# Layer 1's output projection with seven block products for the first two column blocks, and residual reloads spread over three gate/up pairs

### What does this kernel compute?

```python
def _swiglu(h, w_gate, w_up, w_down):
    return (jax.nn.silu(h @ w_gate) * (h @ w_up)) @ w_down

def reference(...):
    for i in range(DEPTH):
        h = _rms_norm(x, mix_norm[i])
        ...
        x = x + jnp.concatenate([mix_out, mem_out], axis=-1) @ w_out   # 2048 x 2048
        x = x + _swiglu(_rms_norm(x, ffn_norm[i]), w_gate[i], w_up[i], w_down[i])
    return _rms_norm(x, final_norm)
```

### What does the change do?

Layer 1's output projection is reordered. Column block 2 is computed first, plainly, for tiles 4 to 7. Column blocks 0 and 1 are then computed for all tiles, two tiles at a time, by seven products of eight matmuls on sums of weight blocks (`wo_sum`) and of activation blocks (`wo_forms`), with every product's bank added to `xs` at once. Block 2 of tiles 0 to 3 and block 3 follow plainly. In the feed-forward of both layers the six reloads at step 38 are split: three are issued there, and one each behind the products of steps 38, 39 and 40; `e6` and `e7` move behind the first two products of step 38, the weight sums of step 39 behind `e7`, and the weight loads of down-projection step 3 wait for the fourth unit of the second group.

```diff
--- before.py
+++ after.py
@@ -1797,8 +1797,8 @@
             def load(key):
                 o_ = base + ("B11", "B21", "B12", "B22").index(key) * w_
                 b_ = BS[n, key]
-                want((n, key), b_, 0, w_, {"B22": [(1, "B12")], "B21": [(1, "B22")]}.get(key, []) if n == 1 else [], lambda: pooldma(lambda q: q.dma_start(out=b_.ap, in_=wd[layer][:, o_:o_ + w_]),
-                                                              [kreg("uin3")] if n == 1 else [], [b_.r()],
+                want((n, key), b_, 0, w_, {"B22": [(1, "B12")], "B21": [(1, "B22")]}.get(key, []) if n == 1 else [("U", 1, 3)] if n == 3 else [], lambda: pooldma(lambda q: q.dma_start(out=b_.ap, in_=wd[layer][:, o_:o_ + w_]),
+                                                              [kreg("uin3")] if n in (1, 3) else [], [b_.r()],
                                                               f"b{key}", G * 0.135,
                                                               after=[P.slotlast["bB12"]] if n == 1 and key in ("B22", "B21") else []))
 
@@ -1876,6 +1876,9 @@
         for t in range(2, 8):
             spdma(lambda q, t=t: q.dma_start(out=xpk[:, (t - 2) * DM:(t - 1) * DM], in_=xs[t * DM:(t + 1) * DM]), [xs.r(t * DM, (t + 1) * DM)],
                   [kreg("xpk%d" % t)], f"xp{t}", 1.05)
+        def reload(t, after=()):
+            spdma(lambda q: q.dma_start(out=xs[t * DM:(t + 1) * DM], in_=xpk[:, (t - 2) * DM:(t - 1) * DM]), [kreg("xpk%d" % t)],
+                  [xs.r(t * DM, (t + 1) * DM)], f"xs{t}", 1.05, after=after)
         load_upto(-1)
         tsum(0)
         for p in range(NFF):
@@ -1884,11 +1887,10 @@
                     pair(p // 2, p == L2B - 2)
                 continue
             if p == L2B:
-                subs(p // 2 - 1, "e6 e7")
-                for t in range(2, 8):
-                    spdma(lambda q, t=t: q.dma_start(out=xs[t * DM:(t + 1) * DM], in_=xpk[:, (t - 2) * DM:(t - 1) * DM]), [kreg("xpk%d" % t)],
-                          [xs.r(t * DM, (t + 1) * DM)], f"xs{t}", 1.05)
-            if p + 1 < NFF and p != 1 and p + 1 != L2A:
+                sn_i[0], up_i[0] = len(snap) - 1, len(upb) - 1
+                for t in (2, 6, 3):
+                    reload(t)
+            if p + 1 < NFF and p != 1 and p + 1 != L2A and p != L2B:
                 tsum(p + 1)
             if p == 0:
                 first = {q: steps(q) for q in range(3)}
@@ -1931,8 +1933,14 @@
                     unit_want(0, tp)
             if p == NFF - 2:
                 break
-            for f in todo:
+            for i, f in enumerate(todo):
                 f()
+                if p == L2B and i < 2:
+                    subs(p // 2 - 1, ("e6", "e7")[i])
+                    if i:
+                        tsum(p + 1)
+            if p in (L2B, L2B + 1, L2B + 2):
+                reload((4, 7, 5)[p - L2B], [P.slotlast[f"h{p % 4}"]])
             load_upto(p)
             if p == NFF - 6 or p == NFF - 3:
                 retire(("fr", rslot(p)))
@@ -2281,10 +2289,10 @@
         if pc + 2 < 6:
             wu[pc + 2] = R.load(w1[6 + pc + 2], True, at=(120, 112)[pc % 2])
 
-    def oproj(t, j, ws):
+    def oproj(t, j, ws, h0=1):
         b = nextbank(OUTB)
         for hf in range(2):
-            hh = 1 - hf
+            hh = (h0 + hf) % 2
             pe([(lambda t_, k=k, hh=hh, hf=hf: t_.matmul(bank(b), G1[t * 2048 + (hh * 8 + k) * 128:t * 2048 + (hh * 8 + k) * 128 + 128],
                                                          ws[hh][k * 512:(k + 1) * 512], start=(hf == 0 and k == 0), stop=(hf == 1 and k == 7)))
                 for k in range(8)], [ws[hh].r(), G1.r(t * 2048 + hh * 1024, t * 2048 + hh * 1024 + 1024)], [PB(b)], 512)
@@ -2292,10 +2300,63 @@
 
     early = {}
     wj = {}
-    last = [(t, 2) for t in (0, 4, 1, 5)] + [(0, 3), (4, 3), (2, 2), (1, 3), (3, 2), (5, 3), (6, 2), (7, 2)] + [(t, 3) for t in (2, 3, 6, 7)]
-    for t, j in [(t, j) for j in range(2) for t in range(8)] + last:
-        for l in {(0, 0): (0, 1), (0, 1): (2,), (0, 2): (3,)}.get((t, j), ()):
-            wj[l] = [R.load(wo1[l * 2 + h], True, at=((120, 184), (32, 40), (120, 112), (32, 40))[l][h]) for h in (1, 0)][::-1]
+    wj[2] = [R.load(wo1[4 + h], True, at=(184, 120)[h]) for h in range(2)]
+    for t in range(4, 8):
+        oproj(t, 2, wj[2], 0)
+    WO = {k: R.load(wo1[l], True, at=at) for k, l, at in (("B11", 0, 0), ("B12", 2, 136), ("B22", 3, 40), ("B21", 1, 32))}
+    WO.update({k: sb("o1" + k, at * KB, 8 * KB, F16) for k, at in (("T1", 8), ("T2", 112), ("T4", 128))})
+
+    def wo_sum(x, y_, o_):
+        x, y_, o_ = WO[x], WO[y_], WO[o_]
+        for i in range(4):
+            sl = slice(i * 1024, (i + 1) * 1024)
+            dve(lambda v, sl=sl: v.tensor_tensor(out=o_[sl], in0=x[sl], in1=y_[sl], op=ALU.subtract),
+                [x.r(sl.start, sl.stop), y_.r(sl.start, sl.stop)], [o_.r(sl.start, sl.stop)], 1024, 2)
+
+    def wo_forms(t0, t1, at):
+        f_ = sb(f"o1f{t0}", at * KB, 8 * KB, F16)
+        g = [[t * 2048 + kh * 1024 for kh in range(2)] for t in (t0, t1)]
+        G = lambda h, kh: (G1[g[h][kh]:g[h][kh] + 1024], G1.r(g[h][kh], g[h][kh] + 1024))
+        F = lambda i: (f_[i * 1024:(i + 1) * 1024], f_.r(i * 1024, (i + 1) * 1024))
+        for o_, x, y_, op in ((F(0), G(1, 0), G(1, 1), ALU.add), (F(1), F(0), G(0, 0), ALU.subtract), (F(3), G(0, 0), G(1, 0), ALU.subtract),
+                              (F(2), G(0, 1), F(1), ALU.subtract)):
+            dve(lambda v, o_=o_, x=x, y_=y_, op=op: v.tensor_tensor(out=o_[0], in0=x[0], in1=y_[0], op=op), [x[1], y_[1]], [o_[1]], 1024, 2)
+        return {"S0": F(0), "S1": F(1), "S2": F(2), "S3": F(3), "A00": G(0, 0), "A10": G(0, 1), "A11": G(1, 1)}
+
+    def wo_prod(b, a_, key, first, last_):
+        w = WO[key]
+        pe([(lambda t_, k=k: t_.matmul(bank(b), a_[0][:, k * 128:k * 128 + 128], w[k * 512:(k + 1) * 512], start=(first and k == 0),
+                                       stop=(last_ and k == 7), skip_group_check=True)) for k in range(8)], [w.r(), a_[1]], [PB(b)], 512)
+
+    wo_sum("B12", "B11", "T1")
+    wo_pairs = [((0, 1), 16, (0, 1, 2)), ((2, 3), 24, (3, 4, 5)), ((4, 5), 144, (0, 1, 2)), ((6, 7), 16, (3, 4, 5))]
+    fm = {}
+
+    def wo_step(i, q):
+        (p_, _, bks), (bi, a_, key, first, last_, dt, j) = wo_pairs[q], WO_STEPS[i]
+        wo_prod(bks[bi], fm[q][a_], key, first, last_)
+        add_x(bks[bi], p_[dt], j)
+    WO_STEPS = ((0, "A00", "B11", True, False, 0, 0), (0, "S1", "T2", False, False, 1, 0), (2, "S3", "B12", True, False, 1, 1),
+                (0, "S0", "T1", False, False, 1, 1), (1, "A10", "B21", True, True, 0, 0), (2, "A11", "T4", False, True, 1, 0),
+                (0, "S2", "B22", False, True, 0, 1))
+    wo_sum("B22", "T1", "T2")
+    fm[0] = wo_forms(*wo_pairs[0][0], wo_pairs[0][1])
+    fm[1] = wo_forms(*wo_pairs[1][0], wo_pairs[1][1])
+    wo_sum("B22", "B12", "B12")
+    wo_sum("B21", "T2", "T4")
+    for si in range(2):
+        for i in range(7):
+            for q in (2 * si, 2 * si + 1):
+                wo_step(i, q)
+            if si == 0 and i == 2:
+                fm[2] = wo_forms(*wo_pairs[2][0], wo_pairs[2][1])
+        if si == 0:
+            fm[3] = wo_forms(*wo_pairs[3][0], wo_pairs[3][1])
+    for t in range(4, 8):
+        early[t] = add_eps([sq_part(t, junkA, 0, 1536)])
+    wj[3] = [R.load(wo1[6 + h], True, at=(112, 32)[h]) for h in range(2)]
+    last = [(t, j) for t in range(4) for t, j in ((t, 2), (t, 3), (t + 4, 3))]
+    for t, j in last:
         oproj(t, j, wj[j])
         if j == 2:
             early[t] = add_eps([sq_part(t, junkA, 0, 1536)])
```

### What did one profiled run look like?

One profiled execution on the slowest core, in us unless ns is written; L12 is line 12 of the kernel. 1 busy time (PEld: TensorE's weight loads), 2 busy tenths in 40 slices (PEclk: granted clock), 3 DMA queues, 4 the chain that ended last, 5 costly groups with the idle time before them and its releaser, 6 DMA issues.

```text
span 2506.3 us, 40237 instructions; the slowest of 8 cores (2487.9 to 2506.3 us)
## 1 busy us (share of the span) xinstructions
PE 2422.6 (97%) x14445; PEld 1350.4 (54%) x14487; DVE 1680.6 (67%) x2874; ACT 939.5 (37%) x1717; POOL 159.5 (6%) x248
## 2 busy tenths in 40 slices
PE   6999999989999999899999999999999999999998
PEld 3455545544566666544444764445666666444443
DVE  3882256657788888556766766338788888466567
ACT  4651256664444444320004444134444444210014
POOL 2000000000000000000000000000000000000003
PEclk9999999999999999999999999999999999999999
DMA  9978735484665566877652443627555566877454
GB/s 165 177 157 151 145 68 121 91 213 135 127 124 108 111 123 127 192 170 147 135 140 40 77 95 68 115 71 169 117 114 111 114 127 123 207 159 162 100 133 151
DMA packets 110498, 324.47 MB, mean 129 GB/s; under 512 B 8800, under 2 KB 59360, under 8 KB 92768
## 3 DMA queue, kind: packets, MB, share of 16 engines
q0 software_dynamic: 45760, 218.40, 49.8%
q1 hardware_dynamic: 64544, 103.50, 12.4%
HBM read 488.09 MB, written 48.89 MB: 214 GB/s over the span
## 4 chain that ended last, share of the span: by engine, by line
PE 85%; DMA 7%; DVE 3%; issue 3%; ACT 2%; POOL 0%; DVEq 0%; ACTq 0%; POOLq 0%; SPq 0%
PE psall L1845 20%; PE psall L1609 16%; PE psall L1660 13%; PE psall L1459 7%; PE psall L870 6%; PE psall L2288 4%; DMA units<-wgu 4%; PE psall L2194 4%; PE psall L785 3%; PE psall L2034 3%; PE psall L717 2%; PE psall L736 2%; DMA stg<-xT 2%; PE psall L1351 1%; DMA ring<-wo 1%
## 5 line engine op out<-in xcount | busy, mean ns | idle before, releaser
L1252 DVE TENSOR_TENSOR xs<-psall,xs 128x512 f32<-128x512 f32 x360 | 244.6, 688 | 237.8 <-PE psall L1845 152.2
L1845 PE MATMUL psall<-b_B,units 128*128 128x512 f16 x1408 | 314.7, 379 | 3.8 <-DMA units<-hid 3.0
L1845 PE MATMUL psall<-b_T,units 128*128 128x512 f16 x1056 | 238.5, 380 | 0.4 <-DVE xs L1252 0.4
L1845 PEld LDWEIGHTS psall<-b_B,units 128*128 128x128 f16 x1408 | 137.4, 98 | 169.7 <-issue 5.9
L1845 PEld LDWEIGHTS psall<-b_T,units 128*128 128x128 f16 x1056 | 103.4, 98 | 125.8 <-issue 3.5
L1860 ACT COPY psall<-psall 128x512 f32<-128x512 f32 x40 | 22.8, 571 | 391.8 <-PE psall L1845 374.7
L1650 ACT COPY snaps<-psall 128x512 f32<-128x512 f32 x204 | 119.4, 586 | 130.2 <-PE psall L1660 103.4
L1660 PE MATMUL psall<-Sq,t2p 128*128 128x512 f16 x544 | 128.5, 379 | 0.0
L1660 PE MATMUL psall<-Sq,t0p 128*128 128x512 f16 x544 | 128.5, 379 | 0.0
L1660 PE MATMUL psall<-Sq,units 128*128 128x512 f16 x544 | 128.5, 379 | 0.0
L1609 PE MATMUL psall<-hTq,units 128*128 128x256 f16 x816 | 117.1, 273 | 0.0
(11 more groups left out here) (330 smaller groups left out, 4727.7 us busy)
## 6 DMA issues: line engine op xcount, KB each, us to landing
units<-wgu POOLq DMA_DIRECT2D x88, 1024.0 KB, 9.7
ring<-w POOLq DMA_DIRECT2D x40, 1024.0 KB, 9.1
b_B<-wd POOLq DMA_DIRECT2D x32, 896.0 KB, 9.8
hid<-fs SPq DMA_DIRECT2D x88, 256.0 KB, 4.0
b_B<-wd POOLq DMA_DIRECT2D x16, 1024.0 KB, 11.3
units<-hid SPq DMA_DIRECT2D x16, 896.0 KB, 6.8
ring<-wo POOLq DMA_DIRECT2D x12, 1024.0 KB, 10.1
xpk<-xs SPq DMA_DIRECT2D x12, 1024.0 KB, 6.5
```

The lines of the kernel that those rows point to most:

```text
L1252: dve(lambda v: v.tensor_tensor(out=xa, in0=bank(b), in1=xa, op=ALU.add), [PB(b), xr], [xr], 512)
L1845: pe([(lambda t, k=k: t.matmul(bank(b), f(u, k), w[k * 512:(k + 1) * 512], start=(first and k == 0), stop=(last and k == hG - 1), skip_gro ...
```

### How long did it take before?

| | |
|---|---|
| time, median of 3 runs | 2516.87 us (2513.41 to 2518.69) |
| the profiled execution: time, span of its slowest core (2) | 2507.86 us, 2506.3 us |
| spans of cores 0 to 7 | 2503.7, 2488.7, 2506.3, 2487.9, 2491.1, 2505.4, 2505.6, 2490.3 us |
| TensorE busy in the span | 2422.6 us (97%) |
| VectorE, ScalarE busy | 1680.6 us (67%), 939.5 us (37%) |
| granted TensorE clock from 2140 to 2200 us, core 2 and core 3 | 0.94 and 1.00 |
| 1 MB output-projection weight load, issue to landing | 10.1 us (median of 12) |

### Did it help?

Change in run time: -0.35%.

The kernel takes 2509.87 us after the change (median of six runs) against 2516.53 us before, measured side by side; the ratio is 0.9965, with a 95% interval from 0.9948 to 0.9982. In two of the six executions the cores of one die ran at a lower granted clock and took longer (2554.95 and 2960.35 us); the ratio leaves them out, and without them the median is 2507.15 us. The profiled execution spans 2503.3 us on its slowest core, now core 1; the eight spans are 2485.5, 2503.3, 2483.3, 2495.5, 2486.9, 2500.6, 2497.5 and 2487.6 us.

A forecast was written before the change was run, and what follows sets the result against it. The prediction took TensorE to set the end where the change acts. From 2516.9 us it subtracted 6 us for the projection and 7 us for the reloads, about 2504 us, with 2494 to 2513 in eight of ten cases.

The forecast's parts named there:

- first term: Layer 1's output projection: 32 fewer matmuls save 7.0 us on every core, less at most 1 us waiting: minus 6 us.
- The count: Blocks 0 and 1 of layer 1's output projection need 224 matmuls in place of 256: 7.0 us less on every core.
- at most 1 us of waiting: Layer 1's output projection: VectorE's sums come while block 2 of four tiles, 64 matmuls or 14 us, runs first.
- The prediction's rival: Layer 1's output projection: four 1 MB weight blocks land serially, TensorE waits 13 us, 2523 us; slower overall had 0.09.
- forecast minus 7 us: Feed-forward reloads, slower cores only: three reloads moved back remove some 7 us of TensorE's 10.9 us cost and later lower clock.
- The mechanism: Feed-forward reloads: VectorE stands 12.6 us before a gate/up load sharing DMA engines, ScalarE behind it, TensorE 7.3 us behind ScalarE.
- The floor: Whole kernel: cores 1, 3, 4 and 7, 15 us shorter, bound what the reload gain on the slower cores can reach.

### Why was the prediction right on the time and wrong on its first term?

**The main cause.** The kernel is 0.35% faster (ratio 0.9965, 0.9948 to 0.9982; medians 2509.9 against 2516.5 us, forecast 2504) for two reasons, both in the feed-forward. The reloads of the residual tiles no longer crowd out gate/up weight loads (7.4 us in the mean of the cores, 12.5 between the longest stretches), and a wait in layer 1's down projection, which the prediction did not look at, is gone (this projection became 5.1 us shorter in the mean). The projection with fewer products takes 4.1 us longer in the mean. With the feed-forward part alone the ratio to before was 0.9955 (0.991 to 0.9999), with the projection part alone 1.0036 (0.9987 to 1.0085). That the time fell inside the forecast range is luck in part: a projection that came out 10 us worse than forecast stood against a gain that was not forecast and reloads that gave more.

**The projection: forecast minus 6 us, measured plus 0.6 to plus 7.6 by core.** The count was right: 32 matmuls fewer, 7.0 us. The step that failed is "at most 1 us of waiting". It set 30 us of new VectorE work against 68 us in which VectorE waited over the whole stretch, and 14 us of plain products ahead of the first sums; it did not add up what VectorE has to do within those 14 us, nor what the next stage needs. From the last gated piece to the first second-level product took 167.5 to 167.7 us on every core before, and 168.1 to 175.2 us after (171.6 in the mean). It failed in two places, both seen in the trace.

1. VectorE's own work ahead of the first sums. TensorE waited 3.3 to 3.9 us on every core for a sum of weight blocks. Behind the last gate VectorE had forms, bank additions and sums for 15.8 us (core 0, from 1585.2 to 1601.0 us), and TensorE ran out of other work at 1597.9. The prediction's rival, that the four weight blocks land one after another and hold TensorE for 13 us, did not happen: the loads did become slow, but VectorE waited 1.3 us for them on the slowest core, at most 0.5 on the others, and not at all on four. With two more tiles of plain work ahead, 6.9 us, the wait for the sum was gone. On the slowest core 16 matmuls behind the wait then took 2.8 us more.
2. The places in memory, which the prediction did not look at. The plain kernel held block 3's weights where nothing else was wanted, and released the gate/up places early; the first gate/up load went out some 90 us before the projection's end. The changed one keeps weights and a sum in those places to the end, the first load goes out some 10 us before it, and the feed-forward starts with 2 to 7 us of waiting for weights. Block 3's weights and one sum moved away, and block 2 done a little sooner, took these waits away.

What stands behind them is a third limit, which held the projection back in the orders tried. In its last part each tile's sum goes through VectorE's addition, ScalarE's norm, TensorE's transposes and VectorE's evictions and forms. With the places free and more plain work ahead, TensorE's waits for sums and loads were gone, yet the stretch was 167.0 us in the mean, 0.5 below the plain kernel and not 7: on core 1 two waits for norms, 4.6 us together, one of 0.6 us for VectorE and slowed instructions behind them were left. Starting the norms earlier by another order made it 174 to 176 us, with VectorE busy 29.9 of 32 us and the addition for the last norm behind its other work. Whether any order earns the 7 us was not shown.

**The reloads: forecast minus 7 us, measured minus 12.5 between the longest.** The two reload stretches together took 169.6 to 183.2 us before and 166.7 to 170.7 us after, by core. The mechanism was right: reloads share the DMA engines with gate/up loads, VectorE stands before a late load, ScalarE behind it, TensorE behind both. On the slowest cores the two gate/up loads issued among the reloads took 22.4 us to land in the median before and 16.4 after, VectorE's longest wait fell from 12.6 to 5.3 us, and TensorE's wait for ScalarE, 7.3 us, vanished, of which the forecast had kept a part. The granted clock in layer 1's stretch (2140 to 2200 us) rose there from 0.94 to 0.97. The stretch around the reloads fell from 92.4 us and more, on the four cores that had it, to 83 to 86 on all in layer 0, and from at most 90.2 to at most 86.8 us in layer 1. With all six reloads put back into one step and the rest of the feed-forward part kept, it was back at 91 to 92 us in layer 0 and 89 to 91 in layer 1, on four cores, with those loads at 23.2 us and a wait of 12.7 us: the spreading does it. In time that kernel still stood at 0.9966 (0.9953 to 0.9979) of before, some 8 us, of which the shorter down projection of layer 1 explains 4.8; the rest is not located.

The Trainium skill, page "DMA: Bandwidth & Descriptors", section "Queues, rings and completion order", says that each DMA engine takes turns between the queue rows that have work, a packet at a time. The trace agrees as far as it goes: loads issued by GpSimd land later while more reloads issued by SyncE are in flight, 22.4 against 16.4 us; the turns themselves show in no row here.

**What the prediction left out.** Layer 1's down projection became 2 to 7 us shorter on every core: 269 to 274 us before, 267 after. It had one wait of 3.0 us (core 2) for a unit's load, which took up to 16.4 us while three weight loads were on their way. The change lets the weight loads of its step 3 stand behind that unit: GpSimd waits for the unit before it issues them, the unit loads land in at most 7.2 us, and the wait is gone. All six kernels with the new condition have 266.3 to 267.9 us, also the one with unspread reloads; the two without it have 268.7 to 273.8 us, and the wait. The condition was not tried alone, without the other order of step 38; the trace speaks for it.

**The floor.** The prediction took the four shorter cores as the floor, 15 us below. They were not one: in the profile after the change the slowest core was one of them, having reached its first second-level product at 646.5 us, where the slowest of before had reached it at 642.7 us and this core itself at 636.2. What a core loses ahead of the changed parts differs by such amounts between cores and executions.

### What carries over to other kernels?

A saving on the busiest engine counts only if the next stage can start earlier. Before counting it, list what the faster stage keeps in memory and until when: buffers that the next stage's first loads need, held to the end of this one, cost the slowest core here as much as the saved products (5.3 us of waiting and 1.7 us of slowed matmuls). Work that fits into another engine's idle time over a whole stretch need not fit where it is wanted: add up what that engine has to do between the moment its inputs exist and the moment the result is needed. Then ask which engine works off the results one by one; here VectorE's evictions and forms and ScalarE's norms set the pace of the last part. Large transfers that nobody needs at once should be issued one behind each step of the work, not all at the head of a stage whose own loads are urgent.

### What did the runs show of the hardware that was not expected?

Waits of nearly the same length left TensorE's clock at its full level of 2.4 GHz on one core and not on another. After the change, core 1 waited 3.93 us for the weight sum, and from 1600 to 1615 us its granted clock was 0.83 in the mean, with the 16 matmuls behind the wait at 6.42 us; the last column but two is the clock:

```profile
1600.00:1615.00 15.00, 11.07 (x43) 4.39 (x41) 13.52 (x23) 0.00 (x0) 0.00 (x0) 0.83 0.81 162
```

Core 0 waited 3.35 us at the same place, its clock stayed at 1.00, and the same 16 matmuls took 3.61 us:

```profile
1590.00:1605.00 15.00, 11.65 (x55) 5.17 (x54) 13.92 (x24) 0.00 (x0) 0.00 (x0) 1.00 0.76 116
```

Core 3, with a wait of 3.37 us, took 4.92 us for them, and core 5, with 3.35 us, 3.61. So a wait of three to four microseconds cost between nothing and 2.8 us beyond itself, the latter with part of the stretch at the lower level of 1.2 GHz.

Five 1 MB output-projection loads, issued within 15 us ahead of the projection, took 16.2 us from issue to landing in the median on core 1 after the change; the four that core 2 issued there within 12 us before it took 11.5. The Trainium skill, page "DMA: Bandwidth & Descriptors", section "Anatomy of one DMA — SWDGE (gpsimd) path", gives a fit of 2.0 us plus the bytes by 436 GB/s, from which one such load would take an estimated 4.4 us. No run here shows one load alone with all cores idle, and the shortest of that projection's loads took 7.9 us on core 1; where loads stand behind one another, the trace's figures decide.
